# A hybrid recurrent layer on 304 rows: everything behind the carried states cut to the 288 rows that are returned

**Profile.** The page is one execution under the profiler, slowest core; times in us unless marked ns, Lnnn a source line. Parts: engine busy times, 40 slices in busy tenths (PEclk is TensorE's granted clock), DMA queues, the critical chain, the costliest instruction groups (busy, mean ns, idle before and its releaser), DMA issues.

```text
span 1927.5 us, 27810 instructions
## 1 busy us (share of the span) xinstructions
PE 1836.8 (95%) x11523; PEld 1640.6 (85%) x11523; DVE 1222.3 (63%) x1424; ACT 1004.0 (52%) x995; POOL 262.7 (14%) x201
## 2 busy tenths in 40 slices
PE   7999999999999999999999999999899999989993
PEld 6999999999999999999999999999566666666661
DVE  5664634637655555664343445443799999999993
ACT  5333654644443443453224333332788888888872
POOL 3001011000000000000000000000234334412441
PEclk9999999999999999999999999999999999999996
DMA  8555554545445554545555585544999999999973
GB/s 207 153 156 140 141 149 127 153 123 140 133 133 146 146 141 134 149 133 161 159 154 153 158 213 161 154 132 163 367 412 418 404 408 413 415 404 400 416 311 112
DMA packets 382188, 418.92 MB, mean 217 GB/s; under 512 B 15567, under 2 KB 362539, under 8 KB 366777
## 3 DMA queue, kind: packets, MB, share of 16 engines
q1 hardware_dynamic: 372889, 393.05, 61.8%
q0 software_dynamic: 7488, 18.39, 3.4%
q10 hardware_dynamic: 1712, 6.04, 1.0%
HBM read 406.93 MB, written 17.98 MB: 220 GB/s over the span
## 4 chain that ended last, share of the span: by engine, by line
PE 76%; DVE 13%; issue 7%; ACT 2%; DMA 2%; SPq 0%; DVEq 0%; ACTq 0%; POOLq 0%
PE bank L667 17%; PE bank L669 17%; PE bank L668 17%; DVE w_low L1837 7%; PE bank L725 3%; PE bank L821 2%; PE bank L823 2%; PE bank L822 2%; PE bank L970 2%; PE bank L972 1%; PE bank L971 1%; DVE HB L1868 1%; PE bank L943 1%; PE bank L944 1%; ACT w_high L1277 1%
## 5 line engine op out<-in xcount | busy, mean ns | idle before, releaser
L1418 DVE TENSOR_TENSOR low<-ring,high 128x2048 fp32r<-128x2048 f32 x172 | 394.2, 2292 | 571.6 <-ACT high L1051 571.4
L667 PE MATMUL bank<-x_high,high 128*128 128x304 f32 x2160 | 662.1, 307 | 0.0
L669 PE MATMUL bank<-x_high,low 128*128 128x304 f32 x2160 | 652.1, 302 | 0.0
L1051 ACT ACTIVATE high<-ring 128x2048 fp32r<-128x2048 f32 x172 | 329.3, 1914 | 542.5 <-DMA ring<-in_w_in 327.5
L668 PE MATMUL bank<-x_low,high 128*128 128x304 f32 x1904 | 572.2, 301 | 0.0
L667 PEld LDWEIGHTS bank<-x_high,high 128*128 128x128 f32 x2160 | 406.0, 188 | 4.7 <-issue 2.7
L669 PEld LDWEIGHTS bank<-x_high,low 128*128 128x128 f32 x2160 | 406.0, 188 | 0.0
L668 PEld LDWEIGHTS bank<-x_low,high 128*128 128x128 f32 x1904 | 358.5, 188 | 1.4
L1837 DVE TENSOR_TENSOR w_low<-ring,w_high 128x2048 fp32r<-128x2048 f32 x128 | 286.3, 2282 | 7.0 <-ACT w_high L1277 6.8
L1277 ACT ACTIVATE w_high<-ring 128x2048 fp32r<-128x2048 f32 x128 | 241.1, 1918 | 31.6 <-PE bank L972 19.1
L943 PE MATMUL bank<-w_high,xs 128*128 128x512 f32 x512 | 209.4, 409 | 27.5 <-DVE w_low L1837 14.3
(11 more groups left out here) (372 smaller groups left out, 2353.1 us busy)
## 6 DMA issues: line engine op xcount, KB each, us to landing
ring<-in_w_in SPq DMA_DIRECT2D x120, 1024.0 KB, 5.6
ring<-in_w_exp_up SPq DMA_DIRECT2D x32, 2048.0 KB, 16.7
ring<-in_w_exp_down SPq DMA_DIRECT2D x30, 2048.0 KB, 15.3
OG<-in_w_exp_gate SPq DMA_DIRECT2D x15, 2048.0 KB, 18.9
XG<-in_w_exp_gate SPq DMA_DIRECT2D x15, 2048.0 KB, 16.3
ring<-in_w_proj_rnn SPq DMA_DIRECT2D x20, 1024.0 KB, 5.9
ring<-in_w_proj_mlstm SPq DMA_DIRECT2D x16, 1024.0 KB, 5.9
ring<-in_w_out SPq DMA_DIRECT2D x16, 1024.0 KB, 5.9
```

Source lines behind the costliest of these rows:

```text
L667: pe.matmul(dst, hi[:, k, :], rhs_high(k), start=(k == 0), stop=False)
L669: last = pe.matmul(dst, lo[:, k, :], rhs_high(k), start=False, stop=(k == KD - 1))
L1051: act.activation(high[n % 4], raw[n % 4], ACT.Copy).then_inc(t_split, 1)
L1418: v.tensor_tensor(low[n % 4], raw[n % 4], high[n % 4].bitcast(F32), ALU.subtract).then_inc(t_rest, 1)
```

**Starting point.**

| | before |
|---|---|
| time, median of 3 | 1930.54 us |
| span of the profiled execution | 1927.5 us |
| TensorE busy | 1836.8 us (95%), 11523 matmuls |
| VectorE busy | 1222.3 us (63%) |
| ScalarE busy | 1004.0 us (52%) |
| GpSimd busy | 262.7 us (14%) |
| DMA | 418.92 MB, mean 217 GB/s |
| chain that ended last | PE 76%, DVE 13%, issue 7%, ACT 2%, DMA 2% |
| of it lines 667, 669, 668 (the product) | 17% + 17% + 17% |

**Computes.**

```python
xp = concatenate([meta_tokens (16 rows), x_prompt (256 rows)]); xs = x_sample (32 rows)
# trunk_layer, for both streams
proj = rmsnorm(x, norm1_w) @ w_in
xr, gr, q, k, v, og, gif, mg_r, mg_m = split(proj)
y_r, conv_new, h_new = rglru_branch(xr, gr, ...)      # convolution and recurrence over xr, gated by gelu(gr)
hm, (C, n, m) = mlstm_sequence(q, k, v, li, lf, ...)  # 8 heads; C, n, m are sums over k, v and the gates gif
y_m = rmsnorm_of_heads(hm) * sigmoid(og)
mix = sigmoid(mg_r) * (y_r @ w_proj_rnn) + sigmoid(mg_m) * (y_m @ w_proj_mlstm)
x = x + mix @ w_out
x = x + hier_moe(rmsnorm(x, norm2_w), ...)            # 16 experts, 2 for each row
y_prompt = rmsnorm(xp, norm_f_w)[:, 16:]              # the meta rows are dropped here
```

**Patch.** With U = 288 for the rows without the meta rows, the tiles of `gr`, `q`, `og` and both mix gates read the columns 16 to 304 of the normalised rows, and write 288 columns. The tiles of `xr`, `k` and `v`, and the small product for the head gates, keep 304, as do the recurrence and the decay rows. Scores and numerators of the heads, both projections, `w_out`, the router, the counting, the gathering and scattering of rows and the final norm take 288 rows; their third tile of rows has 32 in place of 48. The output is stored in three transfers in place of four. The experts still have 64 places each.

```diff
+    U = T - NM
+    UT = [(0, P), (P, P), (2 * P, U - 2 * P)]
+    NU = UT[2][1]
...
-    MAXR = -(-T // CAP)
+    MAXR = -(-U // CAP)
...
+        WIDE = ("xr", "k", "v")
...
-            def product(n, t, rhs_high, rhs_low, ready=None):
+            def product(n, t, rhs_high, rhs_low, ready=None, w=U):
 
                 pe.wait_ge(t_rest, n + 1)
                 bank_free(t)
-                hi, lo, dst = high[n % 4], low[n % 4], bank[place_of(t)][:, 0:T]
+                hi, lo, dst = high[n % 4], low[n % 4], bank[place_of(t)][:, 0:w]
...
+            def xuh(k):
+                return x_high[:, k, NM:T]
+
+            def xul(k):
+                return x_low[:, k, NM:T]
...
             for n in range(1, N_PR):
-                product(n, n, xh, xl)
+                if KIND[n] in WIDE:
+                    product(n, n, xh, xl, w=T)
+                else:
+                    product(n, n, xuh, xul)
...
-                        pe.matmul(bank[place_of(N_PR + 4 * g + j)][:, 0:T], high[n % 4][:, k, :], yh, start=(k == 0), stop=False)
+                        pe.matmul(bank[place_of(N_PR + 4 * g + j)][:, 0:U], high[n % 4][:, k, :], yh, start=(k == 0), stop=False)
...
             for i in range(KD):
-                product(N_MG + i, T_MG + i, xh, xl)
+                product(N_MG + i, T_MG + i, xuh, xul)
             pe.wait_ge(ym_rest, KD)
             for i in range(KD):
                 product(N_PM + i, T_PM + i, lambda k: ym_high[:, k, :],
-                        lambda k: hb_rounded[:, k // 2, (k % 2) * T:(k % 2 + 1) * T])
+                        lambda k: hb_rounded[:, k // 2, (k % 2) * U:(k % 2 + 1) * U])
...
-                for a, (t, n) in enumerate(TT):
+                for a, (t, n) in enumerate(UT):
                     last = pe.transpose(bank[4 + i % 2][:, t:t + n], x_tokens(a, i), ident[0:n, 0:n])
...
-                product(N_OUT + i, T_OUT + i, xh, lambda k: hb_rounded[:, k // 2, (2 + k % 2) * T:(3 + k % 2) * T],
+                product(N_OUT + i, T_OUT + i, lambda k: x_high[:, k, 0:U], lambda k: hb_rounded[:, k // 2, 2 * T + k % 2 * U:2 * T + (k % 2 + 1) * U],
                         ready=mix_rest if i == 0 else None)
```

More of the change, by code:

```diff
@@ L61, in build @@
     TT = [(0, P), (P, P), (2 * P, T - 2 * P)]
+    U = T - NM
+    UT = [(0, P), (P, P), (2 * P, U - 2 * P)]
+    NU = UT[2][1]
+    assert NP == 2 * P and NU == NS
     NL = TT[2][1]
@@ L90, in build @@
     w_ed = A["w_exp_down"][0].rearrange("e (p k) n -> p e k n", p=P)
-    xn2_rows = nc.dram_tensor("xn2_rows", (T, DM), F32)
+    xn2_rows = nc.dram_tensor("xn2_rows", (U, DM), F32)
     m_rows = nc.dram_tensor("m_rows", (2, NH, T), F32)
     slot_token = nc.dram_tensor("slot_token", (SLOTS + P, 2), I32)
-    x_rows = nc.dram_tensor("x_rows", (T, DM), F32)
+    x_rows = nc.dram_tensor("x_rows", (U, DM), F32)
     ctx = ExitStack()
@@ L167, in build @@
         rows0 = at[0]
[L168 to L171, removed]
+        og_s = ml(2 * U)
+        DW = U + TP - P + NL
+        dw, hh, sq = ml(DW), ml(2 * U), ml(2 * U)
+        rd, es, kp, ks = ml(U), ml(U), ml(3 * DQK), ml(DQK)
         selM, selE = ml(T), ml(T)
@@ L174, in build @@
         c0, cn = ml(DV), ml(2 * DV)
-        FREE_EARLY = (at[0] - 3 * DV) // T
+        FREE_EARLY = (at[0] - 3 * DV) // U
         at[0] = rows0
@@ L210, in build @@
         no_token = HBf[:, 2 * BW + 4 * P:2 * BW + 4 * P + (SLOTS + P) // P * 2].bitcast(I32)
-        x2t = [AB[:, :, :].rearrange("p a b -> p (a b)")[:, j * T:(j + 1) * T] for j in range(4)]
+        x2t = [AB[:, :, :].rearrange("p a b -> p (a b)")[:, j * U:(j + 1) * U] for j in range(4)]
         nst_rows = AB[:, GT - 1, 0:P]
@@ L267, in x_tokens @@
         def x_tokens(i, k):
-            n = TT[i][1]
+            n = UT[i][1]
             if i == 2 and k * P >= X2C:
@@ L591, in _ @@
             sp.wait_ge(x2_ready, KD)
-            for i, (t, n) in enumerate(TT):
+            for i, (t, n) in enumerate(UT):
                 sp.dma_start(x_rows[t:t + n, :], xtok[0:n, i, :]).then_inc(x2_stored, 16)
@@ L636, in _ @@
             wait_apart(sp, rounds_ready, y_stored, n * (NPAIR * 32))
-            for i, (t, m) in enumerate(TT):
+            for i, (t, m) in enumerate(UT):
                 sp.dma_start(xfin[0:m, i, :], x_rows[t:t + m, :]).then_inc(xf_loaded[i], 16)
-            for i, (r, p0, n) in enumerate([(0, NM, P - NM), (P - NM, 0, P), (2 * P - NM, 0, PL)]):
+            for i in range(2):
                 sp.wait_ge(fin_out, i + 1)
-                sp.dma_start(O["y_p"][0, r:r + n, :], xfin[p0:p0 + n, i, :]).then_inc(rows_out, 16)
-            sp.dma_start(O["y_s"][0], xfin[PL:NL, 2, :]).then_inc(rows_out, 16)
-            sp.wait_ge(rows_out, 16 * 4)
+                sp.dma_start(O["y_p"][0, i * P:(i + 1) * P, :], xfin[:, i, :]).then_inc(rows_out, 16)
+            sp.wait_ge(fin_out, 3)
+            sp.dma_start(O["y_s"][0], xfin[0:NU, 2, :]).then_inc(rows_out, 16)
+            sp.wait_ge(rows_out, 16 * 3)
         @block.tensor
@@ L739, in scores @@
                 for m, c, n, t in SC:
-                    last = pe.matmul(bank[4][0:m, c:c + n], HB[:, h, T + t:T + t + m], HB[:, h, t:t + n], start=True, stop=True)
+                    last = pe.matmul(bank[4][0:m, c:c + n], HB[:, h, T + t:T + t + m], HB[:, h, max(t - NM, 0):max(t - NM, 0) + n], start=True, stop=True)
                 last.then_inc(pe_scores, 1)
@@ L749, in left @@
                         return ones[0:n, :] if lt is None else HB[0:n, h, HV0 + i * VW + lt * P:HV0 + i * VW + (lt + 1) * P]
-                    pe.matmul(bank[b][:, 0:T], left(0, P), dw[:, 0:T], start=True, stop=False)
-                    pe.matmul(bank[b][:, P:TP], left(1, P), dw[:, T:T + TP - P], start=False, stop=False)
+                    pe.matmul(bank[b][:, 0:U], left(0, P), dw[:, 0:U], start=True, stop=False)
+                    pe.matmul(bank[b][:, P - NM:NP], left(1, P), dw[:, U:U + TP - P], start=False, stop=False)
                     c = SC[2][1]
-                    pe.matmul(bank[b][:, 2 * P:T], left(2, NL), dw[0:NL, c:c + NL], start=False, stop=False)
+                    pe.matmul(bank[b][:, 2 * P - NM:U], left(2, NL), dw[0:NL, c:c + NL], start=False, stop=False)
                     l0 = n0b if lt is None else c0[:, lt * P:(lt + 1) * P]
-                    last = pe.matmul(bank[b][:, TP:T], l0, small2[:, :], start=False, stop=True)
+                    last = pe.matmul(bank[b][:, NP:U], l0, small2[:, :], start=False, stop=True)
                 last.then_inc(pe_num, 1)
@@ L764, in keys_and_squares @@
                 for c in range(2):
-                    last = pe.matmul(bank[5][:, 0:T], ones[:, :], sq[:, c * T:(c + 1) * T], start=(c == 0), stop=(c == 1))
+                    last = pe.matmul(bank[5][:, 0:U], ones[:, :], sq[:, c * U:(c + 1) * U], start=(c == 0), stop=(c == 1))
                 last.then_inc(pe_ss, 1)
@@ L819, in _ @@
                             pe.wait_ge(yr_rest, k + 1)
-                        yh, yl = yr_high[:, k, :], xg_rounded[:, KR + k, 0:T]
-                        pe.matmul(bank[place_of(N_PR + 4 * g + j)][:, 0:T], high[n % 4][:, k, :], yh, start=(k == 0), stop=False)
-                        pe.matmul(bank[place_of(N_PR + 4 * g + j)][:, 0:T], high[n % 4][:, k, :], yl, start=False, stop=False)
-                        last = pe.matmul(bank[place_of(N_PR + 4 * g + j)][:, 0:T], low[n % 4][:, k, :], yh, start=False, stop=False)
+                        yh, yl = yr_high[:, k, :], xg_rounded[:, KR + k, 0:U]
+                        pe.matmul(bank[place_of(N_PR + 4 * g + j)][:, 0:U], high[n % 4][:, k, :], yh, start=(k == 0), stop=False)
+                        pe.matmul(bank[place_of(N_PR + 4 * g + j)][:, 0:U], high[n % 4][:, k, :], yl, start=False, stop=False)
+                        last = pe.matmul(bank[place_of(N_PR + 4 * g + j)][:, 0:U], low[n % 4][:, k, :], yh, start=False, stop=False)
                     last.then_inc(groups_done, 1)
@@ L835, in _ @@
                     for k in range(KR - KD):
-                        yh, yl = yr_high[:, KD + k, :], xg_rounded[:, KR + KD + k, 0:T]
+                        yh, yl = yr_high[:, KD + k, :], xg_rounded[:, KR + KD + k, 0:U]
                         hi, lo = high4[n % 4][:, k, j * P:(j + 1) * P], low4[n % 4][:, k, j * P:(j + 1) * P]
-                        pe.matmul(bank[place_of(N_PR + 4 * g + j)][:, 0:T], hi, yh, start=False, stop=False)
-                        pe.matmul(bank[place_of(N_PR + 4 * g + j)][:, 0:T], hi, yl, start=False, stop=False)
-                        last = pe.matmul(bank[place_of(N_PR + 4 * g + j)][:, 0:T], lo, yh, start=False, stop=(k == KR - KD - 1))
+                        pe.matmul(bank[place_of(N_PR + 4 * g + j)][:, 0:U], hi, yh, start=False, stop=False)
+                        pe.matmul(bank[place_of(N_PR + 4 * g + j)][:, 0:U], hi, yl, start=False, stop=False)
+                        last = pe.matmul(bank[place_of(N_PR + 4 * g + j)][:, 0:U], lo, yh, start=False, stop=(k == KR - KD - 1))
```

(58 more changed lines are left out.)

44 lines of the change are left out of this document (22 added, 22 removed).

**Effect.** Change in run time: -2.3%.

The changed kernel takes 1886.67 us (median of 4 runs, 1883.84 to 1886.84) against 1930.68 us before (1930.17 to 1931.11): a ratio of 0.9773, with a 95% interval of 0.9762 to 0.9785. That is 44.0 us less. The forecast was 1885 us, between 1877 and 1895.

The account below looks back on a forecast made before the run. The prediction took TensorE to bound the kernel up to the experts: 44 us from 6144 narrowed matmuls plus 1 to 2 us from narrower other steps, so 1930.5 less some 45 us, 1885 us, between 1877 and 1895.

Parts of the forecast that it names:

- The pace: In products ahead of the experts, matmul time follows streamed columns: 0.459 and 0.456 ns a column, about 7.2 ns for 16.
- The products as 44 us, the rest as 1 to 2 us: 6144 matmuls ahead of the router, 16 columns fewer, save 44 us; narrower heads, transposes and shorter store may give 1 to 2.
- The expert stage gives nothing: Experts: DMA share 1.00 at 409 GB/s, weights and places as before, so no gain; the stage only begins earlier.
- The rival, a floor under the pace: Loading 128x128 weights might take as long as 304 columns; floor 0.139 us, time about 1930; chance of within 0.2%: 0.03.
- The reading that spoke against it beforehand: In the experts, matmuls adding the halves take 0.108 us with 64 columns, below the 0.132 us expected at 288.
- Losses that could take some back: A head's chain or weight load no longer covered by the shorter products could take back some of the 45 us.

**Why the prediction was right, and where it was not.**

The prediction had the time right: 1885 us forecast with 1877 to 1895, 1886.67 us measured. The main cause is the one it named. TensorE bounds the kernel up to the experts, its pace there follows the streamed columns, and 6144 matmuls stream 288 in place of 304. With 3648 of those matmuls (60 tiles of the input product, 16 of the second mix gate) put back to 304 columns and everything else left narrow, the kernel took 1909.2 us, so those alone carry 22.5 of the 44.0 us. In the kernel before with nothing changed but the columns of all 6144, the time fell from 1930.54 to 1896.89 us, 33.7 us (35.9 us in a later single run). In the two traces the stretches of the products are 42.5 of the 45.6 us by which the spans differ, and TensorE is busy throughout them in both.

Point by point:

- **The pace.** It was read as 0.1395 us at 304 columns and 0.233 us at 512, hence 7.2 ns for 16 columns and about 0.132 us at 288. The changed kernel's trace has 0.1329 us in the loop of the input product, 6.6 ns less than before. The estimated step was near, and slightly high: putting 60 tiles of the loop back cost 17.8 us or 6.2 ns a matmul, putting back the 16 of the mix gate 5.4 us or 7.0 ns. The Trainium skill, page "TensorE: Matmul & The Clock Gate", section "Back-to-back issue gap", has N / 2.4 + 2.5 ns for an isolated matmul at the full clock, which would make 6.7 ns for 16 columns (an estimate from that formula); the steps of 6.2 and 7.0 ns agree, while the level here is higher (139.5 against 129 ns at 304 columns).
- **The products as 44 us, the rest as 1 to 2 us.** This is the term that was mis-sized, and the two errors cancelled; that the sum came within 2 us is in part luck. The products alone gave 33.7 us in four runs and 35.9 in a later one. Taken back from the finished change they are worth about 38 us, an estimate from the 22.5 us that 3648 of the 6144 matmuls cost. The rest of the change is worth the remaining 7.5 to 10 us. Beside the trace of the changed kernel, the two traces with the products alone are 13.1 and 10.5 us longer: 4.8 and 2.5 us of that lie in the experts (next point), 1.5 and 2.4 in `w_proj_mlstm`, 2.9 and 1.5 in the loop, 2.1 and 2.2 at the end behind the last adding of halves. With the meta rows taken out of the experts' traffic as well, the kernel took 1892.59 us, still 5.9 us above the changed one; in its trace 4.0 us lie in `w_proj_mlstm`, where TensorE waited 2.0 us for a weight tile and the granted clock fell behind the wait (0.79 in the next 8 us). What the narrower heads, evacuations and transposes and the shorter store give by themselves was not settled: the end takes 43.4 to 45.8 us in three traces with the shorter store and 45.3 to 47.1 in four without, and the same loop differs by 1.1 and 1.4 us from one execution to another.
- **"The expert stage gives nothing".** It gave 1.3 us, and the step missed is that weights and places are not all that passes there. One step between pairs of experts was 33.3 us before and is 32.2 after, like its neighbours; TensorE's wait for that pair's weights fell from 1.21 to 0.16 us. With the products alone narrowed that step was 36.1 us in one trace and 34.3 in another, behind weight transfers of 22.2 and 21.4 us; with the 16 meta rows given no places at the experts as well, and nothing else changed, it was 32.2 us. That kernel was 4.3 us faster than the four runs with the products alone and 1.6 us faster than the later one. The 32 rows of the meta tokens that were gathered and added held the weights up; 1.5 us of the 36.1 are a fall of the granted clock behind the wait (0.65 over 4 us). The prediction took the DMA share of 1.00 as a sign that the stage would not move; a full DMA is also one that has no room for rows moved for nothing, though that this is why they held the weights up is argued and not shown.
- **The rival, a floor under the pace.** It was given as the strongest way to no gain. The floor exists: with 192, 128 and 64 columns the pace stayed at 0.112 us. But it lies below the 0.1185 us of 256 columns, so it does not act at 288. The reading that spoke against it beforehand, 0.108 us for matmuls with 64 columns that add the halves, held.
- **Losses that could take some back** (a head's chain, a weight load not covered): none shows in the changed kernel; no product ahead of the experts waits for a weight tile in its list of TensorE's waits. The second loss is real all the same: with the products alone narrowed, TensorE waited 1.1 and 2.0 us in front of the fifth tile of `w_proj_mlstm`, whose weights took 15.8 and 16.8 us to arrive (median 6.0) beside transfers that load the layer's input rows a second time. In the kernel before, 15.6 us of the same kind are covered by the slower products. The changed kernel loads no meta rows there, four transfers in place of seven, and its longest weight transfer there is 13.7 us; that the fewer transfers made it shorter is argued and not shown.

**What to carry to other kernels.**

Where an engine is busy all the time, read its pace from distances between starts at two widths; if time per column is the same at both, rows or columns that nobody reads are worth their share of the width, until the pace meets a floor (0.112 us here for matmuls that each load their own 128x128 weights, reached between 256 and 192 columns). Drop the unread rows from the other engines' steps and from the transfers too: the products alone gave 33.7 us and the whole change 44.0. Rows that are moved for nothing beside a stream of weights can hold the weights up, few as they were here. And when a wait names the engine that prepares an operand, look at what that engine was waiting for.

**What the runs showed that had not been expected.**

- The clock fell in a busy stretch: while tiles with 64 columns a matmul ran one behind the other, the granted clock fell from 1.00 to 0.50 (1.2 GHz), and the pace went from 0.112 to 0.2135 us, so that the tiles of 64 columns took longer (36.7 us for four) than tiles of 288 would (25.5). In the product of 288 columns that followed it stayed at 0.50 for another 5 us and was then back at 1.00.
- A few row transfers can hold up a stream of large ones: with 32 rows of the meta tokens, 0.26 MB each way beside some 200 MB of expert weights, TensorE waited 1.2 to 2.5 us for the weights of one pair of experts, the same pair in two executions of one kernel, where the wait without those rows is 0.16 to 0.18 us in four traces.
- Behind a short wait the clock can fall and cost as much again: where TensorE stood for 2.48 us in the experts and for 2.04 us in the second projection, the granted clock went to 0.50 for about 3 us behind it, and 1.5 and 1.7 us more were lost. In another execution, with waits of 2.27 and 2.04 us at the same places, it stayed at 1.00.
